# Restructuring the head pipeline of a gated DeltaNet layer: where three stages of a head run

**Profiler page.** The page is one execution under the profiler, slowest core; times in us unless marked ns, Lnnn a source line. Parts: engine busy times, 40 slices in busy tenths (PEclk is TensorE's granted clock), DMA queues, the critical chain, the costliest instruction groups (busy, mean ns, idle before and its releaser), DMA issues.

```text
span 6159.6 us, 59015 instructions; the slowest of 8 cores (6109.0 to 6159.6 us)
## 1 busy us (share of the span) xinstructions
PE 3983.1 (65%) x21092; PEld 1999.3 (32%) x21092; DVE 2548.8 (41%) x3114; ACT 1544.0 (25%) x2432; POOL 348.0 (6%) x320
## 2 busy tenths in 40 slices
PE   2545454554555555555545555478799997999996
PEld 2222232222322222222222222233344453444443
DVE  3555555555555555565555555311111102101103
ACT  3333333333333333333333333200000001000001
POOL 0000000000000000000000000010111100001000
PEclk9666676666767777677767777687799998999998
DMA  6211212112121112111121111154578763457453
GB/s 142 28 11 11 21 11 21 11 11 21 14 26 16 14 14 24 18 14 14 16 26 14 14 11 17 11 51 46 49 66 77 78 117 48 62 66 92 62 73 78
DMA packets 630572, 233.72 MB, mean 38 GB/s; under 512 B 467216, under 2 KB 627088, under 8 KB 627088
## 3 DMA queue, kind: packets, MB, share of 16 engines
q0 software_dynamic: 609040, 195.19, 30.2%
q1 hardware_dynamic: 21248, 34.76, 1.8%
HBM read 416.70 MB, written 8.39 MB: 69 GB/s over the span
## 4 chain that ended last, share of the span: by engine, by line
PE 47%; DVE 26%; ACT 14%; issue 10%; DMA 2%; DVEq 1%; ACTq 0%; SPq 0%; POOLq 0%
PE ps L194 46%; ACT arena L209 12%; DVE arena L224 8%; DVE arena L239 8%; DVE arena L213 7%; DVE arena L218 3%; ACT L209 2%; PE ps L198 1%; DMA arena<-xg 1%; DVEq L134 1%; DMA arena<-w_up 1%; DMA arena<-w_gate 0%; ACTq L134 0%; DVE arena L231 0%; DMA y<-arena 0%
## 5 line engine op out<-in xcount | busy, mean ns | idle before, releaser
L194 PE MATMUL ps<-arena 128*128 128x512 bf16 (+5 forms) x19684 | 3829.8, 352 | 1838.4 <-ACT arena L209 1004.7
L194 PEld LDWEIGHTS ps<-arena 128*128 128x128 bf16 (+1 forms) x19684 | 1866.4, 112 | 3754.7 <-issue 2601.1
L209 ACT ACTIVATE arena<-ps 128x512 bf16<-128x512 f32 (+7 forms) x1759 | 898.3, 542 | 3973.1 <-PE ps L194 3163.0
L213 DVE TENSOR_TENSOR arena<-ps,arena 128x512 bf16<-128x512 f32 (+3 forms) x349 | 294.5, 874 | 1407.9 <-PE ps L194 960.0
L239 DVE RECIPROCAL arena<-arena 128x1024 f32<-128x1024 f32 (+1 forms) x98 | 540.0, 5510 | 339.4 <-ACT arena L209 339.3
L213 DVE TENSOR_TENSOR arena<-arena 128x512 f32<-128x512 f32 (+5 forms) x660 | 554.5, 856 | 245.7 <-ACT arena L209 201.9
L213 DVE TENSOR_TENSOR arena<-arena,ps 128x512 bf16<-128x512 bf16 (+1 forms) x512 | 351.4, 686 | 631.7 <-PE ps L194 614.9
L179 POOL DMA_DIRECT2D arena<-w_in x193 | 220.5, 1143 | 4427.3 <-PE ps L194 3604.6
L209 ACT ACT_TABLE_LOAD x216 | 277.1, 1283 | 517.9 <-DVE arena L224 353.6
L198 PE MATMUL ps<-arena 128*128 128x128 bf16 (+1 forms) x1408 | 174.6, 294 | 330.3 <-DVE arena L224 156.3
L224 DVE SCALAR_TENSOR_TENSOR arena<-arena,ps 128x128 bf16<-128x128 f32 (+1 forms) x512 | 177.7, 347 | 497.5 <-PE ps L194 470.5
(11 more groups left out here) (12 smaller groups left out, 49.0 us busy)
## 6 DMA issues: line engine op xcount, KB each, us to landing
arena<-w_in POOLq DMA_DIRECT2D x192, 512.0 KB, 6.4
arena<-w_gate POOLq DMA_DIRECT2D x22, 1024.0 KB, 11.2
arena<-w_up POOLq DMA_DIRECT2D x22, 1024.0 KB, 10.1
arena<-w_down POOLq DMA_DIRECT2D x32, 704.0 KB, 7.4
arena<-xg SPq DMA_DIRECT2D x16, 1024.0 KB, 6.4
arena<-w_proj_a POOLq DMA_DIRECT2D x16, 512.0 KB, 6.8
arena<-w_proj_b POOLq DMA_DIRECT2D x16, 512.0 KB, 6.8
arena<-w_out POOLq DMA_DIRECT2D x4, 2048.0 KB, 20.2
```

The lines of the kernel that those rows point to most:

```text
L194: self.op("pe", lambda: nc.tensor.matmul(out, lhsT=lhsT, rhs=rhs, start=start, stop=stop), R, W, sig)
L209: self.op("act", lambda: nc.scalar.activation(out=out, in_=in_, func=func, **kw), R, W)
L213: self.op(e, lambda: E.tensor_tensor(out=out, in0=in0, in1=in1, op=op), R, W)
```

**Starting point.**

- two timed runs: 6124.70 and 6300.58 us, median 6212.64
- the profiled execution: 6160.75 us, span of its slowest core 6159.6 us
- busy, share of the span: PE 65%, PE weight load 32%, DVE 41%, ACT 25%, POOL 6%
- chain that ended last, by engine: PE 47%, DVE 26%, ACT 14%, issue 10%, DMA 2%
- stretch 1000 to 2100 us (half 0): PE 566, DVE 612, ACT 381, POOL 40 us busy of 1100; granted clock 0.69
- stretch 2100 to 3150 us (half 1): PE 563, DVE 593, ACT 377, POOL 37 us busy of 1050; granted clock 0.71
- stretch 4280 to 6160 us (after the heads): PE 1716 us busy of 1880; granted clock 0.94

**Task.**

```python
# 16 heads, head width 128, SEQ 2048, D_MODEL 2048
def gdn_branch(q, k, v, z, b, a, conv_w, A_log, dt_bias, norm_g):
    qkv = silu(causal_dwconv(concatenate([q, k, v]), conv_w))      # 4 taps
    q, k, v = partition(qkv)
    q = l2_norm(q); k = l2_norm(k)                                 # x * rsqrt(sum(x*x) + eps)
    beta = sigmoid(b)
    g = -exp(A_log) * softplus(a + dt_bias)
    # S_t = a_t (I - b_t k_t k_t^T) S_{t-1} + b_t k_t v_t^T, o_t = S_t^T q_t, in chunks
    o = gated_delta_chunked(q, k, v, g, beta)
    return rms_norm(o, norm_g) * silu(z)

h = x
proj = rms_norm(h) @ w_in
o_a = gdn_branch(...)
o_b = sc_b * causal_dwconv(sc_c * sc_h, conv_sc_w)
merged = sigmoid(gate_a) * (o_a @ w_proj_a) + sigmoid(gate_b) * (o_b @ w_proj_b)
h = h + merged @ w_out
h = h + (silu(rms_norm(h) @ w_gate) * (rms_norm(h) @ w_up)) @ w_down
return rms_norm(h)
```

**Patch.** The order of the tasks stays. The pairing changes: stages A and B of task i are now one stream (q and k of stage A alone; then v and z of stage A in turn with the two batches of stage B), and beside it runs stage C of task i-1, which now includes the transposes of V and K. The stream is given 100 steps for 32 of stage C. What stage C reads (QD, PM, AT) is doubled, it has its own norm scratch (SQ2, RN2) and the accumulator bank PB[7]; the second batch of stage B uses PB[5], PB[6] and shares PB[4] with the first. Three slots for weights become two until the heads are done. Of the convolution, the three multiplications and two additions of the first three taps and the copies of HALO move from DVE to POOL. Two yields of stage B are gone.

```diff
@@ -319,12 +319,11 @@
     kb.act(negA.ap, negA.ap, AF.Exp, [negA], [negA])
     kb.ts("dve", negA.ap, negA.ap, -1.0, None, ALU.mult, None, [negA], [negA])
 
-    NW = 3
-    WR = [kb.sb(f"wr{i}", [8192], BF16) for i in range(NW)]
+    WR = [kb.sb(f"wr{i}", [8192], BF16) for i in range(2)]
     wr_state = {"i": 0}
 
     def wslot():
-        b = WR[wr_state["i"] % NW]
+        b = WR[wr_state["i"] % len(WR)]
         wr_state["i"] += 1
         return b
 
@@ -446,11 +445,12 @@
     RN = kb.sb("rn", [1024], F32)
     SETA = [dict(QS=kb.sb(f"qs{i}", [1024], BF16), KT=kb.sb(f"kt{i}", [1024], BF16), VT=kb.sb(f"vt{i}", [1024], BF16),
                  ZS=kb.sb(f"zs{i}", [1024], F32)) for i in range(2)]
-    QD = kb.sb("qd", [1024], BF16)
     BV = kb.sb("bv", [8, 128], BF16)
     KD = kb.sb("kd", [8, 128], BF16)
-    PM = kb.sb("pm", [8, 128], BF16)
-    AT = kb.sb("at", [8, 128], BF16)
+    CSET = [dict(QD=kb.sb(f"qd{i}", [1024], BF16), PM=kb.sb(f"pm{i}", [8, 128], BF16),
+                 AT=kb.sb(f"at{i}", [8, 128], BF16)) for i in range(2)]
+    SQ2 = kb.sb("sq2", [1024], BF16)
+    RN2 = kb.sb("rn2", [1024], F32)
     BSET = [dict(GBC=kb.sb(f"gbc{i}", [4, 128], F32), ET=kb.sb(f"et{i}", [4, 128], F32),
                  RG=kb.sb(f"rg{i}", [4, 128], F32), ATN=kb.sb(f"atn{i}", [4, 128], BF16),
                  NM=[kb.sb(f"nm{i}_{j}", [4, 2, 128], BF16) for j in range(2)]) for i in range(2)]
@@ -470,14 +470,16 @@
 
     a_k = {"k": 0}
 
-    def stageA(half, h, slot, WH, SA_):
+    def stageA(half, h, slot, WH, SA_, ms):
         QS, KT, VT, ZS = SA_["QS"], SA_["KT"], SA_["VT"], SA_["ZS"]
         T0 = half * 1024
         XB_ = xn_buf(T0)
         nm_ = 4 if half == 1 else 3
-        for m in range(nm_):
+        for m in ms:
+            if m >= nm_:
+                continue
             if m < 3:
-                kb.copy("dve", RAW[:, 0:3], HALO[:, h, m, :], [HALO], [RAW])
+                kb.copy("pool", RAW[:, 0:3], HALO[:, h, m, :], [HALO], [RAW])
             for tt in range(2):
                 pi = a_k["k"] % 2
                 a_k["k"] += 1
@@ -492,12 +494,12 @@
             if m == 3:
                 continue
             if half == 0:
-                kb.copy("dve", HALO[:, h, m, :], RAW[:, 1024:1027], [RAW], [HALO])
+                kb.copy("pool", HALO[:, h, m, :], RAW[:, 1024:1027], [RAW], [HALO])
             wc = lambda i: cwqkv[:, m * 16 + h, i:i + 1]
-            kb.ts("dve", CV.ap, RAW[:, 0:1024], wc(0), None, ALU.mult, None, [RAW, cwqkv], [CV])
+            kb.ts("pool", CV.ap, RAW[:, 0:1024], wc(0), None, ALU.mult, None, [RAW, cwqkv], [CV])
             for i in range(1, 3):
-                kb.ts("dve", TP.ap, RAW[:, i:i + 1024], wc(i), None, ALU.mult, None, [RAW, cwqkv], [TP])
-                kb.tt("dve", CV.ap, CV.ap, TP.ap, ALU.add, [CV, TP], [CV])
+                kb.ts("pool", TP.ap, RAW[:, i:i + 1024], wc(i), None, ALU.mult, None, [RAW, cwqkv], [TP])
+                kb.tt("pool", CV.ap, CV.ap, TP.ap, ALU.add, [CV, TP], [CV])
                 yield
             kb.stt("dve", CV.ap, RAW[:, 3:3 + 1024], wc(3), CV.ap, ALU.mult, ALU.add, [RAW, cwqkv, CV], [CV])
             yield
@@ -522,11 +524,12 @@
                 kb.tt("dve", KT.ap, CV.ap, RN.ap, ALU.mult, [CV, RN], [KT])
             yield
 
-    def stageB_batch(half, h, cb, SA_):
+    def stageB_batch(half, h, cb, SA_, CS_):
         QS, KT = SA_["QS"], SA_["KT"]
+        QD, PM, AT = CS_["QD"], CS_["PM"], CS_["AT"]
         bs = BSET[cb]
         GBC, ET, RG, ATN, NM = bs["GBC"], bs["ET"], bs["RG"], bs["ATN"], bs["NM"]
-        X, Y, Z = PB[2 + 3 * cb], PB[3 + 3 * cb], PB[4 + 3 * cb]
+        X, Y, Z = (PB[2], PB[3], PB[4]) if cb == 0 else (PB[5], PB[6], PB[4])
         C0 = half * 8
         cs = cb * 4
         CG = C0 + cs
@@ -565,7 +568,6 @@
             kb.tr(pt[:, 0, c, :], NM[0][:, c, 0, :], ident_b.ap, [NM[0], ident_b], [Z], sig=False)
         for c in range(4):
             kb.tr(pt[:, 1, c, :], ATN[:, c, :], ident_b.ap, [ATN, ident_b], [Z], sig=(c == 3))
-        yield
         kb.copy("act", NM[0][:, :, 1, :], pt[:, 0], [Z], [NM[0]])
         kb.copy("act", AT[:, cs:cs + 4, :], pt[:, 1], [Z], [AT])
         kb.tt("dve", PM[:, cs:cs + 4, :], NM[0][:, :, 1, :],
@@ -600,26 +601,26 @@
                 except StopIteration:
                     gens.remove(g_)
 
-    def stageBC(half, h, SA_):
+    def stageC(half, h, SA_, CS_):
         QS, KT, VT, ZS = SA_["QS"], SA_["KT"], SA_["VT"], SA_["ZS"]
+        QD, PM, AT = CS_["QD"], CS_["PM"], CS_["AT"]
         OA = gdn_state["OA"]
+        SQc, RNc = SQ2, RN2
         C0 = half * 8
-        pv = pbb(2).rearrange("p (a b) -> p a b", a=8)
+        pv = pbb(7).rearrange("p (a b) -> p a b", a=8)
         for c in range(8):
-            kb.tr(pv[:, c, :], VT[:, c * 128:(c + 1) * 128], ident_b.ap, [VT, ident_b], [PB[2]], sig=(c == 7))
-        pv2 = pbb(5).rearrange("p (a b) -> p a b", a=8)
+            kb.tr(pv[:, c, :], VT[:, c * 128:(c + 1) * 128], ident_b.ap, [VT, ident_b], [PB[7]], sig=(c == 7))
+        kb.tt("dve", BV.ap, pv, beta[:, C0:C0 + 8, h].unsqueeze(2).to_broadcast([128, 8, 128]), ALU.mult,
+              [PB[7], beta], [BV])
+        yield
         for c in range(8):
-            kb.tr(pv2[:, c, :], KT[:, c * 128:(c + 1) * 128], ident_b.ap, [KT, ident_b], [PB[5]], sig=(c == 7))
-        yield
-        kb.tt("dve", BV.ap, pv, beta[:, C0:C0 + 8, h].unsqueeze(2).to_broadcast([128, 8, 128]), ALU.mult,
-              [PB[2], beta], [BV])
-        kb.tt("dve", KD.ap, pv2, dkd[:, C0:C0 + 8, h].unsqueeze(2).to_broadcast([128, 8, 128]), ALU.mult,
-              [PB[5], dkd], [KD])
-        yield
-        yield from merge([stageB_batch(half, h, 0, SA_), stageB_batch(half, h, 1, SA_)])
+            kb.tr(pv[:, c, :], KT[:, c * 128:(c + 1) * 128], ident_b.ap, [KT, ident_b], [PB[7]], sig=(c == 7))
+        kb.tt("dve", KD.ap, pv, dkd[:, C0:C0 + 8, h].unsqueeze(2).to_broadcast([128, 8, 128]), ALU.mult,
+              [PB[7], dkd], [KD])
+        yield
         S_ = SST[:, h, :]
         kb.copy("act", SB_.ap, S_, [SST], [SB_])
-        p3 = PB[2]
+        p3 = PB[7]
         for c in range(8):
             CG = C0 + c
             ks = slice(c * 128, (c + 1) * 128)
@@ -639,15 +640,15 @@
             kb.stt("dve", S_, S_, f2(egl)[:, col], p3[:, 384:512], ALU.mult, ALU.add, [SST, egl, p3], [SST])
             yield
         if half == 1:
-            kb.act(SQ.ap, OT.ap, AF.Square, [OT], [SQ])
+            kb.act(SQc.ap, OT.ap, AF.Square, [OT], [SQc])
             yield
             for tt in range(2):
                 tsl = slice(tt * 512, (tt + 1) * 512)
-                kb.mm(PB[3 + tt].ap, ones_b.ap, SQ[:, tsl], True, True, [ones_b, SQ], [PB[3 + tt]])
-                kb.act(RN[:, tsl], PB[3 + tt].ap, AF.Sqrt, [PB[3 + tt], eps_t], [RN], bias=eps_t[:, 0:1], scale=1.0 / 128)
-            yield
-            kb.recip(RN.ap, RN.ap, [RN], [RN])
-            kb.tt("dve", OT.ap, OT.ap, RN.ap, ALU.mult, [OT, RN], [OT])
+                kb.mm(PB[7].ap, ones_b.ap, SQc[:, tsl], True, True, [ones_b, SQc], [PB[7]])
+                kb.act(RNc[:, tsl], PB[7].ap, AF.Sqrt, [PB[7], eps_t], [RNc], bias=eps_t[:, 0:1], scale=1.0 / 128)
+            yield
+            kb.recip(RNc.ap, RNc.ap, [RNc], [RNc])
+            kb.tt("dve", OT.ap, OT.ap, RNc.ap, ALU.mult, [OT, RNc], [OT])
             yield
             kb.stt("dve", OA[:, h, :], OT.ap, gng[:, 0:1], ZS.ap, ALU.mult, ALU.mult, [OT, gng, ZS], [OA])
             yield
@@ -683,29 +684,41 @@
     if tasklist is not None:
         tasks = list(tasklist)
         ntasks = len(tasks)
+
+    def chain(*gs):
+        for g_ in gs:
+            yield from g_
+
+    def stream1(i):
+        half, h = tasks[i]
+        slot, WH = pf[i]
+        SA_, CS_ = SETA[i % 2], CSET[i % 2]
+        return chain(stageA(half, h, slot, WH, SA_, (0, 1)),
+                     merge([stageA(half, h, slot, WH, SA_, (2, 3)),
+                            merge([stageB_batch(half, h, 0, SA_, CS_), stageB_batch(half, h, 1, SA_, CS_)])]))
+
     pf = {0: prefetch_head(*tasks[0])}
-    prev = None
     for i in range(len(tasks) + 1):
         if i + 1 < len(tasks):
             pf[i + 1] = prefetch_head(*tasks[i + 1])
         if (ntasks is None and i == NH) or (ntasks is not None and i == 1):
             kb.free(XNP)
             gdn_state["OA"] = kb.sb("OA", [NH, TOK], BF16)
-        ga = stageA(*tasks[i], *pf[i], SETA[i % 2]) if i < len(tasks) else empty()
-        gb = stageBC(*prev, SETA[(i - 1) % 2]) if prev is not None else empty()
-        run_pair(ga, gb, 50.0, 90.0)
-        prev = tasks[i] if i < len(tasks) else None
+        ga = stream1(i) if i < len(tasks) else empty()
+        gb = stageC(*tasks[i - 1], SETA[(i - 1) % 2], CSET[(i - 1) % 2]) if i >= 1 else empty()
+        run_pair(gb, ga, 32.0, 100.0)
     OA = gdn_state["OA"]
     if stop_after_gdn:
         kb.drain()
         return kb
-    kb.free(RAW, CV, TP, SQ, RN, QD, BV, KD, PM, AT, SB_, ZB, VN, OT)
```

(4 more changed lines are left out.)

**After the run.** Run time went up by 8.2%.

Over all timed runs the changed kernel took 6859.3 us (median of 12) against 6254.2 us before (median of 10). The changed kernel is slower by a ratio of 1.082, 95% interval 1.074 to 1.090; its times lie between 6659.4 and 6729.4 us.

The account below looks back on a forecast made before the run. Chains of dependent work in in-order queues bound the heads; 16 heads at 114 us (+80 us) and 16 at 120 us (-96 us) nearly cancel, so 6180 us, a little above the profiled 6160; 8 in 10 within 5950 to 6420 us.

Parts of the forecast that it names:

- What bounds the heads: In the head part: chains of dependent work in queues kept in order bound it, and no engine does.
- Stage C leaves the path: In each head's task: the change takes stage C, 26 us or more, off the path.
- stage B's wait for its own q and k: Stage B waits for its own head's K; 46 us taken for all of it, against 23 us left before for half.
- The forecast's sum for a task there: Half 0 task: 61 + 7 - 2 + 46 + 2 = 114 us, 5 more than before.
- POOL's slower convolution of q and k: In stage A of each task: 3.3 us more for each of q and k.
- the same sum: Half 1 task: the half 0 sum with 6 us of stage C's tail, 120 us, 6 fewer than before.
- the end of stage C (the output norm): In half 1 tasks: stage C's tail adds 6 us.
- the price of the convolution on POOL: Moved part of a convolution: 4.7 us on DVE, bounded by once and twice that on POOL, taken as 8 us.
- the 46 us that it took for stage B: All of stage B after K's reciprocal, with v and z in its queues, takes 46 us.
- The forecast's own way to a slower kernel: POOL needs 11 us a convolution, also issuing weight loads: 3 us more in three convolutions of 32 heads, 290 us, 6470 us.

**Why the prediction was wrong.**

The forecast was 6180 us, within 2% of the kernel before, with a range up to 6420 us; the kernel took 6660 us. Of the three outcomes the forecast gave "slower by over 2%" the largest chance, 0.37, but no size near this one.

- **What bounds the heads: right.** The forecast said that chains of dependent work in ordered queues bound them and no engine does. DVE's busy time fell from 2549 to 2104 us, and the kernel became 8% slower.
- **Stage C leaves the path, and stage B's wait for its own q and k gives most of that back: right for the first 16 tasks.** The forecast's sum for a task there, with what it allowed for POOL's slower convolution of q and k taken out (6.6 us), is 107 us; with the convolution and the copies of HALO put back on DVE alone the new pairing took 104.1 us, against 109.1 before. It is that close partly by luck: in one task of that run q and k took 55 us up to K's reciprocal where the forecast had 59, and the rest 51 where it had 48. For the other 16 the same sum gives 113 us, and that run took 120.1. The forecast allowed 6 us there for the end of stage C (the output norm); half 1 took 16 us more than half 0. The chain of waits of that run shows why: the norm's reciprocal and two products, and behind them the copy of HALO, the three columns ahead of q's first (3134.81), stand in DVE's queue ahead of the eviction of the next task's q, so that from stage C's last small operations to that eviction 15 us pass (3119.93 to 3135.07). Some of stage C's small operations, 0.28 to 0.36 us each, also lie on the chain between the steps of stage B. The same place one task later, from stage C's last evictions on (start us, us, what):

```profile
3239.69 0.28 ACT arena L209
3240.05 1.06 ACT arena L209
3241.11 0.91 another core or an unknown queue
3242.09 1.28 ACT L209
3243.39 0.69 ACT arena L209
3244.22 0.60 PE ps L194
3244.95 0.69 ACT arena L209
3245.74 6.56 DVE arena L239
```

- **The step that failed: the price of the convolution on POOL.** No row of the kernel before had POOL arithmetic. The forecast bounded the moved part, 4.7 us of DVE operations, by once and twice that and took 8 us. It measured 13.7 us from start to last tap, where DVE took 4.9. The additions fell within the bound, 2.34 us against 1.23 on DVE, 1.9 times. The multiplications did not: 2.86 us against 0.75, 3.8 times. "Twice DVE" is no bound for an operation that DVE itself runs in less than its usual time: 1024 columns take DVE 0.75 us to multiply and 1.23 us to add.
- **The second miss in the same term: how often it counts.** The forecast charged POOL's extra time for q and k and nothing for v, whose convolution it put inside the 46 us that it took for stage B. It counts three times a task, because v's last tap stands in DVE's queue ahead of stage B's products: with v's convolution alone back on DVE the kernel took 6390 us, 269 us less. With both mended, the forecast gives 6180 - 32 x 6.6 + 96 x 8.8 = 6814 us, 2% above the measured time; about 1 us of the 8.8 came back, since with POOL doing the copies and the convolution DVE's reciprocals left the chain (from 6% of it to 1%) and ran beside the matmuls.
- **The forecast's own way to a slower kernel had part of it.** It counted three convolutions but 11 us for each, and so stopped at 6470 us. The reason that it gave, weight loads issued on POOL, is not what the trace shows: the five operations of a convolution follow each other with no load between them, and their own lengths, 3 x 2.86 + 2 x 2.34 = 13.3 us, are nearly all of the 13.7.

The main cause of the outcome is the move of the convolution's first three taps to POOL. Taken back alone (with the small copies of HALO), it turns the 6660 us into 5926 us, 3% faster than the kernel before (6118 us on the same chip). Made alone, in the old pairing, it gives 6727 us. The multiplications are most of it: with only these back on DVE the kernel took 6088 us.

On POOL's prices the Trainium skill, "GPSIMD Engine Reference", section "4.1 Engine selection", says that two-input elementwise work is about twice as slow there as on VectorE, and one-input work runs at roughly line rate. The first agrees with this trace (1.9 times). The second does not hold in this trace for this form, a multiplication of 1024 f32 columns by a scalar for each partition, which took 2.86 us, more than the two-input addition's 2.34; the measurement decides. An estimate by that page, with the 1.23 us of DVE's addition taken for a one-input operation at line rate, is 3 x 1.23 + 2 x 2.46 = 8.6 us for a convolution, against the 13.7 us measured.

**What to carry to other kernels.**

An engine that is idle 94% of the time is not free if its work goes on a chain: what matters is its time for one operation against the old engine's, not its busy share. Where the profile has no row for an engine's operation, the price is the open term of the sum; scaling it from another engine's time went most wrong here for the operation that DVE runs fastest, so measure each form before moving it, or move only work that nothing waits for. A result that nobody needs soon can still be on the path if the instruction that finishes it stands in an ordered queue ahead of others; and a change made of two independent parts should be timed in its four corners, since here the gain of the new pairing, 192 us, was buried under the cost of the convolution on POOL, 733 us.

**What the runs showed of the hardware.**

- On POOL a multiplication of 128x1024 f32 by a scalar for each partition (2833 ns at least, median 2844) is slower than an addition of two tensors of that size (median 2339 ns). On DVE it is the other way round, 747 against 1225 ns. Why POOL's multiplication is so slow was not tried.
- The cost is POOL's own length and not contention with DVE. While POOL worked on a convolution of q or k, DVE stood idle for 12.9 to 13.0 us of it, and the multiplications took their usual time; over 255 of them in the changed kernel's heads the mean, 2858 ns, is 25 ns above the shortest.
- Contention does show where the two engines overlap, but it is small here. A DVE addition of 128x512 f32 that began 0.15 us behind a POOL multiplication took 1.50 us, where the same one just ahead of it took 0.68. Of the POOL multiplications some took longer beside DVE's work, up to 3.90 us; in the old pairing the two ahead of q's convolution in half 1 took 7.08 us together instead of 5.65.
